# A fused two-block network on one core: a longer software pipeline around the query projection, with moved operand splits and gate steps

## What was changed

In the projection of `c_q`, ScalarE, VectorE and TensorE take up the small work of a head in another order: ScalarE's `query_head` runs behind the split of the step and one step later; the wait for all memory copies stands ahead of the first query tile; `key_swap` moves to steps 4 and 5, each ahead of `query_swap`; and the last two heads are finished before the attention rather than within its first steps. On VectorE the memory copies and the splits ahead of the loop are exchanged, and the readout of a tile comes first in each step. In the even mixer the split of the memory operand (`memory_operand`, `memory_low`) moves from ahead of the norm into the steps of the first block, and the steps of the gate's layernorm move two places back, with the last memory tile and the last pair's result ahead of the gating.

```diff
 # TensorE, attention c
             def head_sum(n):
-                query_sum((b5, tile_bank[0])[n // 4], ...)
+                query_sum((b5, b4)[n // 4], ...)
             def query_step(n):
-                if n == 1:
-                    pe.wait_ge(turn_read, n_turn[0])
                 if n in (1, 2):
                     hn_sum(key_norms + n - 1, 1, T, ones)
+                if n in (4, 5):
+                    key_swap(n - 4)
+                if n >= 2:
+                    query_swap(n - 2)
                 if n == 3:
                     pe.wait_ge(hn_ln, key_norms + 2)
-                if n in (3, 5):
-                    key_swap(n // 2 - 1)
-                if n >= 2:
-                    query_swap(n - 2)
                 if n == 7:
-                    pe.wait_ge(tile_read, tile_at[first_of("c_q") + 1] + 1)
+                    pe.wait_ge(hn_roped, ropes[0] + 2)
                 if n >= 3:
                     head_sum(n - 3)
...
             key_norms = hn[0]
+            pe.wait_ge(turn_read, n_turn[0])
             pe.wait_ge(turn_gained, 1)
             for n in range(8):
                 query_step(n)
                 tile_t(first_of("c_q") + n // 4, n % 4, u, REAL)
             query_step(8)
-            head_sum(6)
-            pe.wait_ge(hn_roped, ropes[0] + 2)
+            query_step(9)
+            head_sum(7)
...
             def memory_norm(k):
                 if k == 0:
-                    query_swap(7)
-                    head_sum(7)
-                if k == 2:
-                    pe.wait_ge(query_turned, 8)
+                    pe.wait_ge(query_scaled, 2)
                 if k == 8:
-                    pe.wait_ge(query_scaled, 2)
 # ScalarE, attention c
-            for q in range(2):
-                split_high(phases["c_q"].first, q)
+            stream("c_kv", nothing)          # splits the four quarters of c_q's first block
             key_square(0)
             key_square(1)
-            for q in range(2, 4):
-                split_high(phases["c_q"].first, q)
             for n in range(8):
-                if n >= 1:
-                    query_head(n - 1)
                 if n in (1, 2):
                     key_scale(n - 1)
+                if n < 7:
+                    split_high(phases["c_q"].first + n // 4 + 1, n % 4)
+                if n >= 2:
+                    query_head(n - 2)
                 if n == 7:
                     query_scale(query_r[:, 0], b5[:, 0:8], 1.0 / P, 4)
-                split_high(phases["c_q"].first + n // 4 + 1, n % 4)
                 memory_square(n)
+            query_head(6)
+            split_high(phases["c_q"].first + 2, 3)
             query_head(7)
+            query_scale(query_r[:, 1], b4[:, 0:8], 1.0 / P, 8)
 # VectorE, attention c
             split_low(kv, 3)
-            memory_chunks(0, 2)
             rms_ready()
             for t in range(2):
                 scaled(kc[:, t], t, tile_at[kv] + t, full)
-            split_low(cq, 0)
+                if t:
+                    split_low(cq, 0)
+            memory_chunks(0, 2)
             turn_rs(rs_tok, 3)
...
             dve.tensor_scalar(vc[:, 0], ...)
+            split_low(cq, 2)
             memory_chunks(6, 8)
-            split_low(cq, 2)
+            split_low(cq, 3)
             for n in range(8):
-                if n in (2, 3):
-                    key_scaled(n - 2)
-                if n in (4, 6):
-                    key_turn(n // 2 - 2)
+                scaled(qc[:, n], n % 4, tile_at[cq] + n, REAL)
+                if n in (1, 2):
+                    key_scaled(n - 1)
+                if n in (4, 5):
+                    key_turn(n - 4)
                 if n >= 2:
                     query_turn(n - 2)
                 if n >= 1:
                     query_cos(n - 1)
-                scaled(qc[:, n], n % 4, tile_at[cq] + n, REAL)
-                split_low(cq + n // 4 + 1, n % 4 - 1)
+                if n < 7:
+                    split_low(cq + n // 4 + 1, n % 4)
+            query_turn(6)
+            query_cos(7)
+            query_turn(7)
 # ScalarE, even mixer
-                if layer == 0:
-                    memory_operand()
                 norm_rs(rs[:, REAL], SEQ)
...
-                    for i in range(2):
-                        for t in range(4):
-                            split_high(phases["ev_in"].first + i + 1, t)
-                            gelu(i, t)
+                    for t in range(4):
+                        gelu(0, t)
+                        split_high(phases["ev_in"].first + 1, t)
+                        memory_operand([2 * t, 2 * t + 1])
+                    stream("ev_in", gelu, 1, 1)
 # VectorE, even mixer
-                if layer == 0:
-                    memory_low()
-                    split_low(phases["ev_in"].first, 3)
-                rms_ready()
+                rms_ready()                  # now the first of the layer's steps
...
                     for t in range(4):
                         project_ev(0, t, tile_at[b] + t)
-                        if t >= 1:
-                            split_low(b + 1, t - 1)
+                        split_low(b + 1, t - 1)      # t = 0: the last quarter of ev_in's first block
+                        memory_low([2 * t, 2 * t + 1])
...                  # gate_norm: its last steps from k = 2, 3, 4, 5 to k = 3, 5, 6, 7 (ScalarE's 3 to 4)
-                    project_memory(3, 3, tile_at[b] + 3)         # was: before the gating
-                    pair_result(7)                               # was: after it
-                    split_low(b + 1, 2)                          # was: last
+                    # the loop runs to k = 8 and does these three ahead of the gating
```

More of the change, by code:

```diff
@@ L1334, in head_sum @@
             def head_sum(n):
-                query_sum((b5, tile_bank[0])[n // 4], [(2 * (n % 4) + m, [head_sq[:, n % 2, m * P:m * P + P]]) for m in range(2)])
+                query_sum((b5, b4)[n // 4], [(2 * (n % 4) + m, [head_sq[:, n % 2, m * P:m * P + P]]) for m in range(2)])
             def key_swap(i):
@@ L1384, in _ @@
             query_step(8)
-            head_sum(6)
-            pe.wait_ge(hn_roped, ropes[0] + 2)
+            query_step(9)
+            head_sum(7)
             ropes[0] += 2
+            pe.wait_ge(tile_read, tile_at[b + 1])
             units = []
@@ L2004, in _ @@
             key_square(1)
-            for q in range(2, 4):
-                split_high(phases["c_q"].first, q)
             for n in range(8):
-                if n >= 1:
-                    query_head(n - 1)
                 if n in (1, 2):
                     key_scale(n - 1)
+                if n < 7:
+                    split_high(phases["c_q"].first + n // 4 + 1, n % 4)
+                if n >= 2:
+                    query_head(n - 2)
                 if n == 7:
                     query_scale(query_r[:, 0], b5[:, 0:8], 1.0 / P, 4)
-                split_high(phases["c_q"].first + n // 4 + 1, n % 4)
                 memory_square(n)
+            query_head(6)
+            split_high(phases["c_q"].first + 2, 3)
             query_head(7)
+            query_scale(query_r[:, 1], b4[:, 0:8], 1.0 / P, 8)
             def memory_norm(k):
-                if k == 1:
-                    query_scale(query_r[:, 1], tile_bank[0][:, 0:8], 1.0 / P, 8)
                 if k == 8:
@@ L2087, in gate_norm @@
                             act.activation(gt, gv, ACT.Square).then_inc(M["g_sq"], 1)
-                        if k == 3:
+                        if k == 4:
                             act.wait_ge(M["g_stat"], 2)
@@ L2870, in memory_norm @@
             def memory_norm(k):
[L2872 to L2876, removed]
                 if k == 9:
@@ L3013, in gate_norm @@
                                 .then_inc(M["g_stat"], 1)
-                        if k == 2:
+                        if k == 3:
                             dve.wait_ge(M["g_sq"], 1)
@@ L3017, in gate_norm @@
                                 .then_inc(M["g_stat"], 1)
-                        if k == 3:
+                        if k == 5:
                             dve.wait_ge(M["g_ln"], 1)
                             link(dve.tensor_tensor(groups, groups, g_var.unsqueeze(2).to_broadcast(wide), ALU.mult))
-                        if k == 4:
+                        if k == 6:
                             link(dve.tensor_tensor(gv, gv, ln_g.unsqueeze(1).to_broadcast([P, 2, BLOCK]), ALU.mult))
-                        if k == 5:
+                        if k == 7:
                             dve.tensor_tensor(gv, gv, ln_b.unsqueeze(1).to_broadcast([P, 2, BLOCK]), ALU.add)\
                                 .then_inc(M["g_n"], 1)
-                    for k in range(8):
+                    for k in range(9):
                         if k >= 1:
                             memory_tiles(2 * k - 1, 2 * k)
-                        pair_maximum(k)
-                        pair_normalise(k)
```

(10 more changed lines are left out.)

## The computation

```python
def rmsnorm_2(x, g): ...            # x * rsqrt(mean(x*x) + eps) * g, over the last axis

# attention c (8 query heads, 2 key heads of 128): project, norm each head, rotate, attend
qkv = rmsnorm(x) @ w_qkv_c
q, k = rope(rmsnorm(heads(q), g_q)), rope(rmsnorm(heads(k), g_k))
x = x + (softmax(q @ k.T * scale) @ v) @ w_out_c

def even_mixer(h, positions, w_in, q_gain, k_gain, w_s, b_s, ln_g, ln_b, w_out):
    q, k, v, pu, pv = jnp.split(h @ w_in, ...)
    q = partial_rope(rmsnorm_2(heads(q), q_gain), positions)
    k = partial_rope(rmsnorm_2(heads(k), k_gain), positions)
    a = moba_attention(q, k, heads(v))
    u, vg = gelu(pu), gelu(pv)
    g = chunked_spatial_gating(u, vg, w_s, b_s, ln_g, ln_b)   # layernorm of vg, mix, times u
    return jnp.concatenate([a, g], axis=-1) @ w_out
# later: cross-attention, whose keys and values are rmsnorm_2(mem, norm_mem_kv) @ w_kv
```

## The kernel as it stood

| what | value |
|---|---|
| median of three runs | 1651.44 us (1651.39 to 1652.32) |
| the profiled execution's own time | 1652.32 us |
| its span in the trace | 1650.5 us |
| TensorE matmul (PE) busy | 1582.4 us, 96% |
| weight loads (PEld) busy | 1522.2 us, 92% |
| VectorE (DVE) busy | 1118.6 us, 68% |
| ScalarE (ACT) busy | 791.6 us, 48% |
| GpSimd (POOL) busy | 189.1 us, 11% |
| chain that ended last: PE, DVE, ACT, issue | 86%, 9%, 2%, 2% |

### One profiled run, no edit

The page is one execution under the profiler, slowest core; times in us unless marked ns, Lnnn a source line. Parts: engine busy times, 40 slices in busy tenths (PEclk is TensorE's granted clock), DMA queues, the critical chain, the costliest instruction groups (busy, mean ns, idle before and its releaser), DMA issues.

```text
span 1650.5 us, 31485 instructions
## 1 busy us (share of the span) xinstructions
PE 1582.4 (96%) x12628; PEld 1522.2 (92%) x12628; DVE 1118.6 (68%) x2014; ACT 791.6 (48%) x1360; POOL 189.1 (11%) x200
## 2 busy tenths in 40 slices
PE   6988899999999999999999999999989899999997
PEld 5875898999999799999998899999989899999997
DVE  5884463677677858777878765766667566666666
ACT  4536233544344554444645565544445446554443
POOL 2680310200003120000200102000020002010000
PEclk9998698999999999999999999999999999999999
DMA  6411000454546125545444333655444444254652
GB/s 217 153 52 51 1 1 6 167 186 158 197 155 201 65 103 205 178 178 204 154 154 154 130 127 103 204 205 170 162 153 162 145 154 174 82 191 168 204 179 77
DMA packets 125813, 236.55 MB, mean 143 GB/s; under 512 B 2615, under 2 KB 50026, under 8 KB 125690
## 3 DMA queue, kind: packets, MB, share of 16 engines
q1 hardware_dynamic: 124393, 230.29, 40.2%
q0 software_dynamic: 1296, 4.53, 0.9%
HBM read 233.76 MB, written 1.05 MB: 142 GB/s over the span
## 4 chain that ended last, share of the span: by engine, by line
PE 86%; DVE 9%; ACT 2%; issue 2%; DMA 1%; SPq 0%; POOL 0%; DVEq 0%; ACTq 0%; POOLq 0%
PE ps L613 48%; PE ps L660 6%; PE ps L659 6%; PE ps L658 6%; PE ps L621 5%; DVE w_lo L2219 3%; PE ps L803 3%; PE ps L764 1%; PE ps L969 1%; PE ps L987 1%; PE ps L709 1%; DVE hidden L2270 1%; PE ps L777 1%; PE ps L744 1%; DVE u_lo L2239 1%
## 5 line engine op out<-in xcount | busy, mean ns | idle before, releaser
L1586 ACT ACTIVATE w_hi<-raw 128x1024 fp32r<-128x1024 f32 x440 | 461.0, 1051 | 283.8 <-PE ps L660 138.5
L2219 DVE TENSOR_TENSOR w_lo<-raw,w_hi 128x1024 fp32r<-128x1024 f32 x440 | 540.8, 1229 | 7.9 <-ACT w_hi L1586 7.8
L613 PE MATMUL ps<-u_hi,w_hi 128*128 128x256 f32 (+1 forms) x1480 | 430.7, 291 | 13.0 <-DVE u_lo L2239 5.2
L613 PE MATMUL ps<-u_hi,w_lo 128*128 128x256 f32 (+1 forms) x1480 | 423.9, 286 | 0.0
L613 PE MATMUL ps<-u_lo,w_hi 128*128 128x256 f32 (+1 forms) x1480 | 423.5, 286 | 0.0
L613 PEld LDWEIGHTS ps<-u_hi,w_hi 128*128 128x128 f32 x1480 | 283.6, 192 | 19.3 <-issue 7.2
L613 PEld LDWEIGHTS ps<-u_hi,w_lo 128*128 128x128 f32 x1480 | 283.6, 192 | 0.0
L613 PEld LDWEIGHTS ps<-u_lo,w_hi 128*128 128x128 f32 x1480 | 282.8, 191 | 0.6
L613 PE MATMUL ps<-a_hi,w_hi 128*128 128x256 f32 (+1 forms) x864 | 248.7, 288 | 6.7 <-DVE a_lo L2239 4.5
L613 PE MATMUL ps<-a_lo,w_hi 128*128 128x256 f32 (+1 forms) x864 | 245.9, 285 | 0.0
L613 PE MATMUL ps<-a_hi,w_lo 128*128 128x256 f32 (+1 forms) x864 | 245.5, 284 | 0.0
(11 more groups left out here) (416 smaller groups left out, 2310.4 us busy)
## 6 DMA issues: line engine op xcount, KB each, us to landing
raw<-in_w_ff_dram SPq DMA_DIRECT2D x32, 2048.0 KB, 8.6
raw<-in_ffn_w_gu_dram SPq DMA_DIRECT2D x44, 1024.0 KB, 6.7
raw<-in_ffn_w_down_dram SPq DMA_DIRECT2D x10, 2048.0 KB, 7.7
raw<-in_xa_w_kv_dram SPq DMA_DIRECT2D x8, 2048.0 KB, 9.0
raw<-in_od_w_in_dram SPq DMA_DIRECT2D x6, 2048.0 KB, 7.9
raw<-in_w_in_ab_dram SPq DMA_DIRECT2D x5, 2048.0 KB, 7.8
raw<-in_ev_w_in_dram SPq DMA_DIRECT2D x5, 2048.0 KB, 7.9
raw<-in_xa_w_q_dram SPq DMA_DIRECT2D x4, 2048.0 KB, 7.8
```

The lines of the kernel that those rows point to most:

```text
L613: mm = pe.matmul(bank[:, 0:n], wx[:, q, k * P:(k + 1) * P], x[ux][:, k, ts], start=k == 0 and i == 0, stop=k == KD - 1 and i == 2)
L1586: act.activation(quarter(w_hi, b, q), raw_quarter(b, q), ACT.Copy).then_inc(high_split, 1)
L2219: dve.tensor_tensor(quarter(w_lo, b, q), raw_quarter(b, q), quarter(w_hi, b, q).bitcast(F32), ALU.subtract)\
```

## A guess before measuring

TensorE was taken to bound the kernel, with no idle time in the query loop to give back. The terms 2.7 + 5.2 - 0.4 + 0.3 summed to +7.8 us, so 1659.2 us, range 1654.5 to 1664.0 us.

## On the chip

Run time went up by 1.1%.

The changed kernel takes 1670.64 us in the median (1664.6 to 1674.21), against 1651.41 us before. The ratio is 1.0114, 95% interval 1.0084 to 1.0146, so it is slower by some 19 us (14 to 24 us). The prediction was 1659.2 us, 1654.5 to 1664.0 us. The profiled execution of the changed kernel took 1663.7 us, only 11.4 us more than that of before, because the stretch ahead of the attention c, which the change leaves alone, ran 8.4 us shorter at a higher granted clock (0.80 rather than 0.63 between 150 and 200 us); the traces are therefore compared stretch by stretch.

What follows compares the result with a forecast made beforehand.

Steps and rivals of the forecast that it cites:

- Wait ahead of the first query tile: Front of c's query loop: the first tile waits for the last two memory copies behind a weight split, about +2.7 us.
- Waits in the query loop: Loop of the query tiles in c: TensorE waits for late squares and the second key swap, together +5.2 us.
- head sums: Query loop: squares behind ScalarE's weight split come late, 1.0 us in steps 3, 6 and 7, about 0.5 in step 4.
- second key swap: Query loop, step 5: it waits for the tile's readout and three VectorE operations of 0.42 us, about 1.7 us.
- Finishing the last heads ahead of the softmax: End of c: removes a 1.6 us wait, but the same VectorE work precedes the first maximum, about -0.4 us.
- Mixer's first block: Even mixer: TensorE nearly gapless; the last quarter's low split (1.23 us) now comes behind the norm, +0.3 us.
- The gate's later steps: Even mixer's gate: moving its steps later was put at zero.

## Looking back

### Why the prediction was wrong

The direction was right and the size was not: forecast were +7.8 us, measured +19 us (14 to 24). The main cause is that the new program orders put work of ScalarE and VectorE ahead of what TensorE needs next, in the attention c and in the even mixer alike: the change in c alone cost 10.6 us (6 to 15), the change in the mixer alone 8.3 us (4 to 12). The forecast counted 7.5 us for the first half and 0.3 us for the second, so it failed chiefly in the mixer.

- **Wait ahead of the first query tile, forecast 2.7 us.** It was 2.6 us. With the wait for the memory copies put one tile later, it was gone and the c stretch fell by 2.7 us. The wait was right in mechanism and size. Left out was that the tile behind the wait ran at half clock, 4.38 us rather than 2.84 us.
- **Waits in the query loop, forecast 5.2 us.** The trace shows 3.8 us at the head sums, which waited for squares standing behind a weight split (1.0 to 1.1 us in steps 3, 6 and 7 and 0.6 us in step 4, where 1.0 and 0.5 us were forecast), and 1.8 us at the second key swap (forecast 1.7 us): 5.6 us. This was right step by step. The tile ends show 6.8 us, since what follows a wait also shows its full latency (0.58 to 0.61 us for a head sum that takes 0.34 us in the flow). With the square put back ahead of the split the head sums waited no more, and c took 91.2 rather than 95.8 us. The key swap's wait is read from the trace; no run took it away.
- **Finishing the last heads ahead of the softmax, forecast -0.4 us.** From the end of the last query tile to the end of the attention it was 1.0 us less, but the waits there were 1.9 us (0.6 and 1.3) against 1.8 us (1.6 and 0.2) before. The clock was 0.87 to 0.89 at the attention's start before and 1.00 after, and with the change in c alone, where it fell there to 0.50, the same stretch took 37.2 us, against 36.7 us before and 35.7 us in the changed kernel. So no gain by the order itself is shown.
- **Mixer's first block, forecast +0.3 us by a late low split of a weight quarter.** This step failed. The late split made TensorE wait for nothing; missed was that the memory operand's pieces tie ScalarE and VectorE into rounds: GELU waits for the readout, the readout for low parts, these for ScalarE's high parts behind GELU and split. A round took 3.05 us, where a split and a GELU took 1.26 us before. So TensorE waited 3.6 us for weights at the token block (the second weight block), and its next tiles ran at half clock: 6.2 us with the wait. With the operand alone put back ahead of the norm, 5.7 us of these were gone; the load of GELU's table (1.28 us), which now stands ahead of the first split, is left with at most 0.5 us.
- **The gate's later steps, forecast zero.** This step failed too. TensorE waited 2.4 us for the last step of the gate's layernorm, and 2.3 us for the output operand, and the stretch to the output product's end grew by 3.4 us. With the steps put back two pairs, 1.0 us was gone; another 1.0 us lies in the weight split and the last pair's result ahead of the gating, by difference; 1.4 us is the output product's start at half clock (22.99 rather than 21.58 us for its 180 matmuls).
- **The clock.** The forecast had no term for it. In the profiled execution, three waits of 2.3 to 3.6 us were each followed by a stretch at 0.50, worth 1.5 us at the first query tile, 2.6 us at the token block, and 1.4 us at the output product: 5.5 of the 19.8 us by which the trace is longer from c on. With a wait taken away the fall could move to another one: with the wait for the copies one tile later, the sixth query tile took 4.48 us in place of the first. So each such sum holds for one execution, and the waits alone account for the larger part.

### What to carry to other kernels

Where TensorE has hardly a gap, moving the other engines' work has little to win, and here it cost 19 us: go through every step of TensorE and ask what stands ahead of the instruction that releases it on that engine, a weight split of 1.06 us above all. When a piece of work is spread over the steps of two engines, write down the round that each waits for the other in; here it was 3.05 us, and TensorE waited though ScalarE was busy for 48% and VectorE for 67% of the span. To a new wait of TensorE add a chance of the clock's fall: waits of 1.8 to 3.6 us were followed by one in some or all of the traces here, at up to 2.6 us each.

### What the runs showed of the hardware

The clock's fall behind a wait isn't fixed by the length of the wait alone. Behind the same 2.6 us wait the first query tile took 4.38, 4.62 and 4.60 us in three traces and 3.08 and 3.11 us in two others. In the fourth, and in the trace without the wait, it was the sixth tile that ran at half clock, 4.33 and 4.48 us, behind the 1.8 us wait of the key swap; in the fifth, the attention's start. So with all of c's new waits the c stretch took 95.8 to 97.5 us in four traces, wherever the clock fell. Behind the 1.9 us wait for the last operand of the mixer, the first 27 matmuls took 3.44 to 3.46 us in six traces and 4.97 and 4.98 us in two.

With the 3.6 us wait ahead of it the token block took 13.95 to 14.31 us in five traces, and behind 0.5 us or none 11.61 to 11.64 us in three. With the 2.3 us wait ahead of it the output product's run of 180 matmuls took 22.92 to 23.11 us in five traces. A sixth trace, that with the memory operand alone put back, has the same order around the gating, but there the clock fell one wait earlier, behind the 2.4 us for the layernorm (0.51 between 928 and 930 us): the next wait shrank to 1.0 us, the run took 21.55 us, and from the last memory tile to its end it took 31.0 us rather than 32.2 us. So what a fall costs also hangs on the work that it meets.
